# An encoder layer with expert retrieval: a quarter of the prompt's expert rows computed in the experts stage, and x loaded in the first block

**Profiler page.** How to read it: one execution, slowest core, us unless ns; L and a number is a source line. 1 busy time by engine, 2 the same in 40 slices (tenths; PEclk the granted TensorE clock), 3 DMA queues, 4 the chain that set the end, 5 groups by cost and what they waited for, 6 DMA issues and landing times. The chain is left out here.

```text
span 4240.1 us, 36688 instructions
## 1 busy us (share of the span) xinstructions
PE 3338.7 (79%) x10454; PEld 1696.0 (40%) x10454; DVE 3044.0 (72%) x7036; ACT 799.8 (19%) x1604; POOL 2622.7 (62%) x2612
## 2 busy tenths in 40 slices
PE   6774995666676746888888888888888888888887
PEld 3453553444444433333333333333433333333333
DVE  1258676888888858777777777777777777777774
ACT  0331111444444421111101101011111101011100
POOL 0000465555555527777777777777777777777775
PEclk9887997888888878999999999999999999999998
DMA  8503788978778779999999999999999999999997
GB/s 340 218 27 124 251 309 313 342 276 285 282 281 287 286 273 384 420 419 415 419 416 415 419 413 416 410 413 417 413 419 412 419 419 410 415 414 414 414 407 318
DMA packets 429646, 1499.27 MB, mean 354 GB/s; under 512 B 47200, under 2 KB 67760, under 8 KB 427184
## 3 DMA queue, kind: packets, MB, share of 16 engines
q0 software_dynamic: 368640, 1342.34, 80.5%
q1 hardware_dynamic: 45432, 127.50, 7.9%
q10 hardware_dynamic: 15416, 27.58, 1.7%
HBM read 1463.91 MB, written 33.33 MB: 353 GB/s over the span
## 5 line engine op out<-in xcount | busy, mean ns | idle before, releaser
L1718 PE MATMUL e_acc<-e_up,e_diag 128*128 128x512 f32 x4096 | 1951.2, 622 | 330.4 <-DMA e_up<-in_up,e_idx 224.8
L1621 DVE CUSTOM_DVE_ANT_0 e_down<-e_down,e_h_ps 128x1024 f32<-128x1024 f32 x1024 | 1244.4, 1220 | 659.6 <-DMA e_down<-in_down,e_idx 657.4
L1718 PEld LDWEIGHTS e_acc<-e_up,e_diag 128*128 128x128 f32 x4096 | 761.9, 196 | 1480.4 <-issue 814.9
L1548 POOL DMA_INDIRECT e_down<-in_down,e_idx x1024 | 994.6, 971 | 369.9 <-issue 243.8
L1548 POOL DMA_INDIRECT e_up<-in_up,e_idx x1024 | 995.8, 972 | 336.1 <-issue 262.3
L284 POOL DMA_INDIRECT w_in_a<-in_up,a_idx_up x192 | 226.1, 1178 | 270.1 <-DVE sums L315 206.9
L575 PE MATMUL p_acc<-w_in_a,p_h1t 128*128 128x512 f32 x640 | 285.4, 605 | 50.5 <-DVEq L493 47.8
L1351 ACT ACTIVATE e_gate_e<-e_best,e_neg_b 128x16 f32<-128x16 f32 x64 | 19.7, 307 | 1460.8 <-DVEq L1404 1460.8
L1154 PE MATMUL a_turn<-ident_sb,a_prob 128*128 128x128 f32 x784 | 139.9, 316 | 175.4 <-ACT a_prob_t L831 152.5
L276 POOL DMA_INDIRECT w_in_a<-in_down,a_idx_down x192 | 219.5, 1143 | 74.1 <-issue 52.4
L315 DVE SCALAR_TENSOR_TENSOR sums<-w_in_a,a_wgt,sums 128x1024 f32<-128x1024 f32 x192 | 246.5, 1284 | 24.6 <-DMA w_in_a<-in_up,a_idx_up 14.6
(11 more groups left out here) (212 smaller groups left out, 3321.1 us busy)
## 6 DMA issues: line engine op xcount, KB each, us to landing
wm<-in_w_mod SPq DMA_DIRECT2D x6, 4096.0 KB, 21.7
w_in_a<-in_w_in SPq DMA_DIRECT2D x4, 4096.0 KB, 19.4
e_down<-in_down,e_idx POOLq DMA_INDIRECT x1024, 9.8
e_up<-in_up,e_idx POOLq DMA_INDIRECT x1024, 9.8
w_in_a<-in_w_query SPq DMA_DIRECT2D x1, 8192.0 KB, 25.8
p_xt<-in_x_t SPq DMA_DIRECT2D x10, 512.0 KB, 3.3
scratch_qt<-p_qk_t ACTq DMA_DIRECT2D x10, 512.0 KB, 3.3
a_q_t<-scratch_qt SPq DMA_DIRECT2D x20, 256.0 KB, 6.2
```

Of the source, the lines that this page charges most:

```text
L1548: pool.indirect_dma_start(ring, None, table, bass.IndirectOffsetOnAxis(ap=index, axis=0)).then_inc(landed, 16)
L1621: nc.vector.tensor_tensor_reduce(row, row, h2_ps[:], 1.0, 0.0, ALU.mult, ALU.add, dots[n % 2][:, s:s + 1]).then_inc(dotted, 1)
L1718: mm = nc.tensor.matmul(acc[t % 2][:, c * 512:(c + 1) * 512], diag[n % 2][:, s, :], up[:, r % RING, c * 512:(c + 1) * 512], start=n % PH = ...
```

**Timings so far.**

| what | before |
|---|---|
| time, median of 2 runs | 4248.12 us (4243.81 to 4252.43) |
| the profiled execution: its time / its span | 4241.94 / 4240.1 us |
| mean granted TensorE clock, share of full speed | 0.92 |
| PE / VectorE / ScalarE / GpSimd busy | 3338.7 / 3044.0 / 799.8 / 2622.7 us |
| moved by DMA | 1499.27 MB, mean 354 GB/s |

**Task.**

```python
def _encoder_layer(x, c, ...):
    mod = (silu(c) @ w_mod + b_mod)[:, None, :]
    sh1, sc1, gt1, sh2, sc2, gt2 = split(mod, 6)
    h = x * (1 + sc1) + sh1
    x = LN1(ALPHA * x + (1 + gt1) * mixer(h))       # dilated and banded attention, w_in, w_out
    h = x * (1 + sc2) + sh2
    return LN2(ALPHA * x + (1 + gt2) * peer(h))

def peer(hc):                                       # hc: 128 tokens x 1024
    q = (hc @ w_query).reshape(t, 8, 2, 128)        # 8 heads, two halves each
    # idx, gate: the best 16 of 16384 experts by product keys, per token and head
    u = expert_down[idx]                            # (t, 8, 16, 1024) gathered rows
    act = gelu(einsum('thkd,td->thk', u, hc))
    wgt = gate * act
    return einsum('thk,thkd->td', wgt, expert_up[idx])
```

**Change tried.** The side rows worked off per prompt tile beside each sample tile of the sample's attention go from 12 to 8. What this leaves over, the last two heads (`LATE = 2`) of each prompt tile, 4 units of 16 rows, becomes the first 4 units of the experts stage, ahead of the sample's 64; their indices and gates, picked in the prompt's attention, are kept in `idx_late` and `gate_late`. A prompt tile's result is now `sums` plus what TensorE has added in PSUM. The retrieval for the sample's first units runs during the last late units instead of ahead of the first gather. Separately, x and the rotary angles of the prompt are loaded in the modulation's block, and the stores of zeros go from there to the projection's block.

```diff
-PROJ_CHUNK, ATT_CHUNK = 8, 12
-assert 4 * PROJ_CHUNK + 8 * ATT_CHUNK == PH * TOPK
+PROJ_CHUNK, ATT_CHUNK = 8, 8
+LATE = 2
+assert 4 * PROJ_CHUNK + 8 * ATT_CHUNK + LATE * TOPK == PH * TOPK
...
 # modulation, sync engine
-            sp.wait_ge(zeroed, 1)
-            for slot in (0, 3, 4, 13):
-                sp.dma_start(io["kb"][slot], zeros[:]).then_inc(stored, 16)
-                sp.dma_start(io["vb"][slot], zeros[:]).then_inc(stored, 16)
-            sp.wait_ge(stored, 16 * 8)
+            for b in range(2):
+                sp.dma_start(keep["xt"][b][:], io["x_t"][b]).then_inc(keep["x_loaded"][b], 16)
+                sp.dma_start(keep["trig"][b][:], io["trig"][b]).then_inc(keep["x_loaded"][b], 16)
...
 # projection of the prompt, sync engine: no loads of x; the rest of w_in and w_mod at once, then
+                for slot in (0, 3, 4, 13):
+                    sp.dma_start(io["kb"][slot], keep["zeros"][:]).then_inc(mod_stored, 16)
+                    sp.dma_start(io["vb"][slot], keep["zeros"][:]).then_inc(mod_stored, 16)
...
 # experts
-    UNITS = tiles * PH
+    EARLIER = prompt_tiles * LATE
+    PICKS = tiles * PH
+    UNITS = EARLIER + PICKS
...
+            def index(n, s):
+                if n < EARLIER:
+                    return keep["idx_late"][:, n * TOPK + s:n * TOPK + s + 1]
+                return idx[(n - EARLIER) % 4][:, s:s + 1]
...
-            pool.wait_ge(rt.idx_ready, 3)
             for s in range(TOPK):
                 down_row(0, s)
             for n in range(UNITS):
-                if n + 1 < UNITS:
-                    pool.wait_ge(rt.idx_ready, n + 4)
+                if EARLIER <= n + 1 < UNITS:
+                    pool.wait_ge(rt.idx_ready, n + 1 - EARLIER + 3)
...
             def residual(t):
+                units = (t + 1) * LATE if t < prompt_tiles else EARLIER + (t - tile0 + 1) * PH
+                dve.wait_ge(upped, units * TOPK)
+                experts_sum = acc[t % 2][:]
                 if t < prompt_tiles:
-                    experts_sum = keep["sums"][t][:]
-                else:
-                    dve.wait_ge(upped, (t - tile0 + 1) * PH * TOPK)
-                    experts_sum = acc[t % 2][:]
+                    chain.then(nc.vector.tensor_tensor(z[:], keep["sums"][t][:], experts_sum, ALU.add))
+                    experts_sum = z[:]
...
-            for m in range(2):
-                for part in range(rt.PARTS):
-                    pick_part(part, m)
             for n in range(UNITS):
...
-                    if TOPK - rt.PARTS <= s and n + 2 < UNITS:
-                        pick_part(s - (TOPK - rt.PARTS), n + 2)
+                    if TOPK - rt.PARTS <= s and pick_of(n) is not None:
+                        pick_part(s - (TOPK - rt.PARTS), pick_of(n))
```

More of the change, by code:

```diff
@@ L139, in modulation @@
         sig = sb("sig", [P, 2 * DC])
-        zeros = sb("zeros", [P, P])
         cols = ctx.enter_context(nc.psum_tensor("cols", [P, 4, P], F32))
@@ L146, in modulation @@
         cols_done = sem("m_cols_done")
-        zeroed, bias_zeroed = sem("m_zeroed"), sem("m_bias_zeroed")
-        stored = sem("m_stored")
+        bias_zeroed = sem("m_bias_zeroed")
         block = ctx.enter_context(nc.Block())
@@ L178, in _ @@
             nc.vector.memset(keep["mod_bias"][:], 0.0).then_inc(bias_zeroed, 1)
-            nc.vector.memset(zeros[:], 0.0).then_inc(zeroed, 1)
+            chain(nc.vector.memset(keep["zeros"][:], 0.0))
             chain(nc.vector.memset(keep["silu"][:], 0.0))
@@ L347, in sem @@
             return ctx.enter_context(nc.semaphore(f"p{seq}_{name}"))
-        xt = [sb(f"xt{b}", [P, DC, P]) for b in range(2)]
+        xt = [sb(f"xt{b}", [P, DC, P]) for b in range(2)] if side else keep["xt"]
         h1t = [sb(f"h1t{b}", [P, DC, P]) for b in range(2)]
         proj = [sb(f"proj{b}", [P, INW]) for b in range(2)]
-        trig = [sb(f"trig{b}", [P, 2 * HALF]) for b in range(2)]
+        trig = [sb(f"trig{b}", [P, 2 * HALF]) for b in range(2)] if side else keep["trig"]
         rot_c = sb("rot_c", [P, 16, 2, HALF])
@@ L361, in projection @@
         tr = [ctx.enter_context(nc.psum_tensor(f"p{seq}_tr{c}", [P, 4, P], F32)) for c in range(2)]
-        x_loaded = [sem(f"x{b}") for b in range(2)]
+        x_loaded = [sem(f"x{b}") for b in range(2)] if side else keep["x_loaded"]
         h1_ready = sem("h1_ready")
@@ L395, in emit @@
                 sp.dma_start(trig[b][:], io["trig"][i * 2 + b + tile0]).then_inc(x_loaded[b], 16)
-                if side and b == 0 and isinstance(i, int) and i == 0:
+                if b == 0 and isinstance(i, int) and i == 0:
                     for p in range(2):
@@ L401, in emit @@
                     sp.dma_start(keep["w_in_b"][:], w_in[:, :, 2048:INW]).then_inc(keep["w_in_loaded"], 16)
-            pairs(sp, emit)
-            if not side:
+            if side:
+                pairs(sp, emit)
+            else:
                 w_in = io["w_in"].rearrange("(c p) n -> p c n", p=P)
@@ L414, in _ @@
                         keep["mod"][g * STRIP:g * STRIP + 2, EARLY:, :]).then_inc(mod_stored, 16)
-                sp.wait_ge(mod_stored, 16 * STRIPS)
+                sp.wait_ge(mod_stored, 16 * (STRIPS + 8))
         if side:
@@ L1080, in _, with picked @@
             merge(last)
+            def picked(what, m):
+                e, t = m % PH, m // PH
+                if e < PH - LATE:
+                    return keep[what + "_all"][:, m * TOPK:(m + 1) * TOPK]
+                at = (t * LATE + e - (PH - LATE)) * TOPK
+                return keep[what + "_late"][:, at:at + TOPK]
             def pick_pair(m):
@@ L1086, in pick_pair @@
                 for b in range(2):
-                    chain(nc.vector.tensor_copy(keep["idx_all"][:, (m + b) * TOPK:(m + b + 1) * TOPK], idx[b][:]))
+                    chain(nc.vector.tensor_copy(picked("idx", m + b), idx[b][:]))
                 dve.wait_ge(rt.gated, m + 2)
@@ L1092, in pick_pair @@
                 for b in range(2):
-                    chain(nc.vector.tensor_scalar(keep["gate_all"][:, (m + b) * TOPK:(m + b + 1) * TOPK],
-                                                  rt.gate_e[b][:], rt.gate_s[b][:, 0:1], None, ALU.mult))
+                    chain(nc.vector.tensor_scalar(picked("gate", m + b), rt.gate_e[b][:], rt.gate_s[b][:, 0:1],
+                                                  None, ALU.mult))
                 chain.wait()
@@ L1099, in add_rows @@
                     side_rows.add_row(dve, 1, last, k)
-            add_rows(0, 8)
+            add_rows(0, ATT_CHUNK)
             if not side:
@@ L1107, in _ @@
             residual(last)
-            add_rows(8, 10)
             if not side:
@@ L1115, in _ @@
                     chain.close()
-            add_rows(10, ATT_CHUNK)
             if side:
@@ L1492, in landed, with tile_of, opens, closes @@
             return keep[way][r % RING] + (r // RING + 1) * 16
+        def tile_of(n):
+            return n // LATE if n < EARLIER else tile0 + (n - EARLIER) // PH
+        def opens(n):
+            return n == 0 or tile_of(n - 1) != tile_of(n)
+        def closes(n):
+            return n + 1 == UNITS or tile_of(n + 1) != tile_of(n)
         def finished_tile(n):
-            if n < prompt_tiles:
-                return n
-            return (n - 1) // PH + 1 if n % PH == 1 else None
+            return tile_of(n - 2) if n >= 2 and closes(n - 2) else None
+        def pick_of(n):
+            m = n + 2 - EARLIER
+            return m if 0 <= m < PICKS else None
         @block.sync
         def _(sp):
+            sp.dma_start(h2[:], io["h2"][0]).then_inc(h2_in, 16)
             w_query = io["w_query"].rearrange("(c p) n -> p c n", p=P)
-            late = ((4, 6), (7, 8))
-            for lo, hi in late:
-                sp.dma_start(keep["w_in_a"][:, lo:hi, 0:rt.QW], w_query[:, lo:hi, 0:rt.QW]).then_inc(
+            for lo, hi in ((4, 6), (7, 8)):
+                sp.dma_start(keep["w_in_a"][:, lo:hi, :], w_query[:, lo:hi, :]).then_inc(
                     keep["w_query_loaded"], 16)
             rt.load(sp, io, tile0)
[L1510 to L1513, removed]
             for j in range(2):
@@ L1522, in _ @@
             load_gate2(0)
[L1523 to L1534, removed]
-                    sp.wait_ge(h2_moved, t + 1)
[L1536 to L1542, removed]
+            sp.dma_start(x2a[:], io["x2a"][0]).then_inc(res_in, 16)
+            for t in range(TILES):
+                if t + 1 < TILES:
+                    sp.wait_ge(h2_moved, t + 1)
+                    sp.dma_start(h2[:], io["h2"][t + 1]).then_inc(h2_in, 16)
+                if t:
+                    sp.wait_ge(stat_ready, t)
+                    sp.dma_start(x2a[:], io["x2a"][t]).then_inc(res_in, 16)
+                    if t == prompt_tiles:
+                        load_gate2(1)
+                    sp.wait_ge(y_ready, t)
+                    sp.dma_start(io["y"][t - 1], y[:]).then_inc(y_stored, 16)
+                if tile0 <= t < TILES - 1:
```

(99 more changed lines are left out.)

2 lines of the change are left out of this document (removed).

**Outcome.** The edit cost 1.3% of the run time.

| kernel | median us | runs | ratio to the kernel before, 95% interval |
|---|---|---|---|
| before | 4248.12 (4243.81 to 4252.43) | 2 | |
| after | 4299.27 (4295.81 to 4302.72) | 2 | 1.0126 [1.0104, 1.0147] |

The change makes the kernel slower by 1.3%, 51 us at the medians. The runs of one kernel lie up to 9 us apart, which covers the difference between 51 and 60.6.

What follows compares the result with a forecast made beforehand. The prediction took DMA to bound the experts stage and VectorE, then VectorE and PE in turns, the sample's attention. 162 + 3 - 119 - 20 - 8 = +18 us gave 4266 us, range 4222 to 4302 us.

Steps and rivals of the forecast that it cites:

- The row's price in the experts stage: Experts stage: two gathers, 1.05 MB at 415 GB/s, cost 2.53 us a row, 162 us for the 64 moved rows.
- 162 + 3 - 20 = +145 us: After the attention: 162 us for rows, 3 us for prompt tiles' extra addition and change of tile, 20 us less for gathers.
- The change of stage: Where attention meets experts, gathers start with the block's loads instead of waiting 51.44 us for indices: 20 us less.
- The early load of x: At the start, x and the angles loaded in the first block hide most of VectorE's 9.26 us wait: 8 us less.
- The attention: Sample's attention: VectorE loses 160 us of work, then alternates with PE as the limit; three quarters come out, 119 us less.
- The strongest way to the other side: Sample's attention: the whole 160 us leaves, as PE's gaps close and its clock rises; about 23 us faster, 4225 us.

**Why the prediction was right in its direction and wrong in its size.**

The forecast was 4266 us, 18 us slower; the kernel took 4299.27 us, 51 us slower, inside the stated range of 4222 to 4302 us, but by 3 us only: the range held by luck as much as by its terms.

**The cause of the loss.** 64 rows were moved from a stage where a row cost 1.3 us of time to one where it costs 2.57. In the experts stage the DMA engines are full, 414 GB/s at a share of 1.02, and a sample tile of 128 rows takes 329.0 us in the kernel before and 329.3 us after: 2.57 us a row, 164 us for the 64. In the attention of the sample, the same 64 rows simply left out made the kernel 85 us faster (4158.01 against 4243.33 us). 164 less 85 is a loss of 79 us, and the gathers that start earlier at the change of stage take back about 18 of it. The 61 us that are left are the 60.6 us between the profiles; the medians, of two runs each, are 51 us apart.

**The row's price in the experts stage: right.** The forecast took 2.53 us from the bytes of two gathers and the rate of 415 GB/s, and 162 + 3 - 20 = +145 us for all from the end of the attention on. The profiles have +146.9 us. The page "DMA: Bandwidth & Descriptors" of the Trainium skill gives in its section Specifications a ceiling of 435 GB/s for the fabric. The 414 to 420 GB/s of these traces lie just under it and agree with it.

**The change of stage: right.** The first gather had waited for the first unit's indices; the prompt's indices lie ready. The time from the last store of the attention to the first dot product fell from 39.8 to 27.2 us. With 64 x 2.57 = 164 us for the rows, 147 us in all mean that 18 us were saved net of the extra work, against 20 - 3 = 17 forecast. The 18 is what remains of the sum; no run measured the change of stage alone.

**The early load of x: too high, and of little weight.** Forecast 8 us. The prompt's first tile was stored 9 us earlier, but the projection of the sample ended only 4.6 us earlier. Putting the load back alone gave 4302.39 us against 4299.27 with it, which the spread of the runs does not resolve.

**The attention: this step failed.** The forecast said that VectorE has the most work there, that with 64 rows less it falls to about 460 us, below the 506.7 us of PE, that the two then take turns as the limit, and that three quarters of the 160 us come out (120 us, put down as 119). It was 82 us. Throughput was the wrong model. After the change VectorE is busy for 473 and PE for 473 of 650 us, and neither sets the pace. The long heads (heads 8 to 15 of each sample tile, with 1024 keys; heads 0 to 7 have 384 and are the short ones) are paced by a chain that goes round through three engines: mask on VectorE, exp and copy on ScalarE, transposes, value sums and the next scores on PE, and the next mask; the one row between the masks of a pair hides in it for all but 0.9 us. From the mask of head 12 to that of head 14 it takes 10.2 us with three rows in between as well as with two; VectorE's wait for the scores there grew from 0.51 to 3.03 us, and over 56 long masks from 9.7 to 63.6 us.

The runs bear it out, though the account had to be mended on the way. Its first form forecast too much twice: the same rows placed beside the odd heads alone were to make the kernel 38 us faster and made it 15 us slower (4314.07 us), since the pair 12 to 14 got shorter by only 0.9 us and the short heads took 4.3 us more; and with 64 further rows left out, 33 us came back where at least 90 were forecast, with no engine busy for more than 75%. The mended form, in which another way round without any row takes over at 9.3 us, was tested by an additional 0.78 us copy per long head on ScalarE, which is half idle. It made the kernel with the change 32 us slower (forecast 19 to 35) and the kernel before 10 us (forecast 10 to 18), though not in all the places forecast.

By the page "Perfetto Trace Analysis" of the Trainium skill, section Engine Utilization, a kernel whose matmul and memory utilization are both low is bound by latency. The attention after the change, with PE busy for 73% of it and a DMA share of 0.66, is low in neither and was paced by a chain all the same, so these runs neither confirm the rule nor speak against it.

The shortfall of 37 us can be placed. For each inner sample tile the time from one tile to the next fell by 11.7 us (100.5 to 88.8), for 20 us of work taken away. The short heads gave 8.4 of 10, the long ones 3.3 of 10. If the long heads had given what the short ones did, 5 us more per tile, the eight tiles would have come out near 40 us shorter (an estimate). Two pairs of long heads gave nothing: 12 to 14, at 10.2 us in both kernels, and 10 to 12, at 10.6 us before and 10.9 us after. In 10 to 12 the way round is mask, exp, copy, transposes, value sums and scores, without a row of VectorE in it. PE has been idle for 5.6 us or more when it comes to the transposes, and it does them and most of the value sums at a granted clock of 0.50 (1.94 and 3.61 us in the kernel after, against 1.10 and 1.95 us at 1.00), which is 2.5 us, as much as a row.

**The strongest way to the other side** was that all 160 us leave the attention because PE's gaps close. They did not close: PE's busy share of the stretch went from 68 to 73%. Its clock did rise, from 0.83 to 0.89, and its busy time fell from 506 to 473 us, but the stretch got no more than 82 us shorter.

**What to carry to other kernels.**

Side work that fills a stage's gaps costs what the stage gets shorter without it, not its busy time: leave it out once and measure, before it is moved. Here the gain also fell with the second piece taken away (1.3 us a row for the first 64, 0.5 us for the next), so a place with full DMA engines, where a row costs 2.57 us, is the last one to move it to. A wait that appears on the relieved engine, with the pitch of the loop unchanged, is the sign in the trace.

**What the hardware showed that was not expected.**

- A half idle ScalarE is no free place: 64 additional copies of 0.78 us (50 us of busy time) cost 32 us in one kernel and 10 us in the other.
- Gathers issued together with a block's loads land later, but it was not they that held up the first dot product. In the kernel after, the first gather is issued at 1458.70 us and lands 9.4 us later; in the kernel before, with the loads issued ahead of it done, it took 4.5 us. The dot product starts only at 1480.45 us, because VectorE opens the block with a wait for `iota`, which the late units do not use and whose load, issued at 1460.42 us, took 20.0 us to land. GpSimd then waits 13.63 us for a free place in its ring. The early start still pays, because the DMA engines move 396 GB/s from the first gather to the first dot product. What a later wait for `iota` would gain was not measured.
- PE came out of its longer gaps at half its clock. The eight transposes of a long head took 1.94 us each time PE had been idle for 7.5 to 8.2 us (kernel before) or 5.6 to 5.8 us (kernel after), seven times in each, and 1.06 to 1.09 us after gaps of up to 1.5 us. In the example below the granted clock is 0.50 from 1165.29 to 1168.00 us and 1.00 from 1171.80 to 1173.00 us, which is 1.2 and 2.4 GHz:

```profile
1165.29 1.94 PE L1154 MATMUL a_turn<-ident_sb,a_prob 128*128 128x128 f32 x8 [7.50 <-ACT a_prob_t L831]
...
1171.80 1.10 PE L1154 MATMUL a_turn<-ident_sb,a_prob 128*128 128x128 f32 x8
```
